# Out-projection by token halves and an early start of the gate and up products

## What was changed

In layer 0, the out-projection takes the latents' tiles first, over all four chunks of w_out, and then the context's tiles, for which the four chunks are streamed and split again. The latents' residual and LayerNorms are placed under the context's half of the out-projection. The turn of tile 2 is placed between the last two tiles' matmuls and that of tile 3 behind them. The first three weight chunks of gate and up (`fg` 0, `fu` 0, `fg` 1) are then multiplied with the latents' 256 columns; after that the context's tiles are turned, and the same three chunks are multiplied with the context's 256 columns. All further chunks run over 512 columns as before. `fg` 1 has banks 4 and 5 of its own; a semaphore `y_read` counts the residuals that have read their banks. In layer 1 the order stays.

```diff
         v = w["w_out"][l].rearrange("(g k p) n -> g p k n", k=4, p=P)
-        for dh in range(2):
-            for kk in range(2):
-                chunks.append((("out", l, dh, kk), [(0, (4, 512), v[kk, :, :, dh * 512:(dh + 1) * 512])]))
+        for half in OUT_HALVES[l]:
+            for dh in range(2):
+                for kk in range(2):
+                    chunks.append((("out", l, half, dh, kk), [(0, (4, 512), v[kk, :, :, dh * 512:(dh + 1) * 512])]))
...
+OUT_HALVES = ((1, 0), (1,))
...
-        ln_uses = [(0, 1, range(TT)), (0, 2, range(TT)), (1, 1, range(TT)), (1, 2, range(2, TT))]
+        ln_uses = [(0, 1, range(TT)), (0, 2, (2, 3, 0, 1)), (1, 1, range(TT)), (1, 2, range(2, TT))]
...
+        def out_bank(l, t, dh):
+            if l == 0 and t < 2:
+                return 2 + 2 * dh + t
+            return 4 - 4 * dh + t % 2
...
                 pe.wait_ge(mod_done, mod_at[(l, 11)] + 1)
-                for dh in range(2):
-                    for kk in range(2):
-                        v = split_chunk(("out", l, dh, kk), (4, 512))
-                        pe.wait_ge(mlo_ok, 4 * l + 2 * kk + 2)
-                        if dh == 1:
+                for half in OUT_HALVES[l]:
+                    for dh in range(2):
+                        if half == 1 and dh == 1:
                             pe.wait_ge(g_mul, 16 * l + 16)
-                        for i, t in enumerate(range(t0[l], TT)):
-                            cols = slice(t * P, (t + 1) * P)
-                            for k in range(4):
-                                last = kk == 1 and k == 3
-                                kc = 4 * kk + k
-                                mm3(psum[:, 4 - 4 * dh + i, :], (m_hi[:, kc, cols], m_lo[:, kc, cols]),
-                                    [x[:, k, :] for x in v], start=(kk == 0 and k == 0), stop=last,
-                                    sig=y_mm if last else None, free=w_used if t == TT - 1 and k == 3 else None)
+                        if half == 0 and dh == 1:
+                            pe.wait_ge(y_read, 2)
+                        for kk in range(2):
+                            v = split_chunk(("out", l, half, dh, kk), (4, 512))
+                            pe.wait_ge(mlo_ok, 4 * l + 2 * kk + 2)
+                            for t in (2 * half, 2 * half + 1):
+                                cols = slice(t * P, (t + 1) * P)
+                                for k in range(4):
+                                    last = kk == 1 and k == 3
+                                    kc = 4 * kk + k
+                                    mm3(psum[:, out_bank(l, t, dh), :], (m_hi[:, kc, cols], m_lo[:, kc, cols]),
+                                        [x[:, k, :] for x in v], start=(kk == 0 and k == 0), stop=last,
+                                        sig=y_mm if last else None, free=w_used if t % 2 and k == 3 else None)
+                                if half == 0 and dh == 1 and kk == 1:
+                                    turn_tile(1, t, 2 + t)

             def dense_mixer():
+                first = [(0, 0), (0, 1), (1, 0)]
+
+                def gate_up(fp, m, cols, end):
+                    v = split_chunk((("fg", "fu")[m], fp), (KD, 256))
+                    for i in range(2):
+                        if fp >= 1 and (fp, m) not in first:
+                            pe.wait_ge(fa_done, 2 * fp - 1 + i)
+                        for k in range(KD):
+                            last = k == KD - 1
+                            mm3(psum[:, (4 if (fp, m) == (1, 0) else 2 * m) + i, cols],
+                                [x[:, k, i * P:(i + 1) * P] for x in v], (h_hi[:, k, cols], h_lo[:, k, cols]),
+                                start=(k == 0), stop=last, sig=(fg_mm, fu_mm)[m] if last and end else None,
+                                free=w_used if last and i == 1 and end else None)
+
+                pe.wait_ge(ht_act, tiles_before[1] + 2)
+                pe.wait_ge(ht_dve, tiles_before[1] + 2)
+                pe.wait_ge(y_read, 4)
+                gate_up(0, 0, slice(CTX, NTOK), False)
+                pe.wait_ge(y_read, 6)
+                gate_up(0, 1, slice(CTX, NTOK), False)
+                pe.wait_ge(y_read, 8)
+                gate_up(1, 0, slice(CTX, NTOK), False)
+                for t in range(2):
+                    turn_tile(1, 2 + t, t)
                 pe.wait_ge(ht_act, tiles_before[2])
                 pe.wait_ge(ht_dve, tiles_before[2])
+                for fp, m in first:
+                    gate_up(fp, m, slice(0, CTX), True)
                 for fp in range(FT // 2):
-                    for m, kind in enumerate(("fg", "fu")):
-                        v = split_chunk((kind, fp), (KD, 256))
-                        for i in range(2):
-                            if fp >= 1:
-                                pe.wait_ge(fa_done, 2 * fp - 1 + i)
-                            for k in range(KD):
-                                last = k == KD - 1
-                                mm3(psum[:, 2 * m + i, :], [x[:, k, i * P:(i + 1) * P] for x in v],
-                                    (h_hi[:, k, :], h_lo[:, k, :]), start=(k == 0), stop=last,
-                                    sig=(fg_mm, fu_mm)[m] if last else None, free=w_used if last and i == 1 else None)
+                    for m in range(2):
+                        if (fp, m) not in first:
+                            gate_up(fp, m, slice(0, NTOK), True)
                         if m == 0 and 3 <= fp < 9:
...
-                turn_tiles(2 * l + 1)
+                if l:
+                    turn_tiles(2 * l + 1)
...
                 split_hi(q_out + 3)
+                if l == 1:
+                    norm_chain(3)
+                else:
+                    n, at = stats_before[1], tiles_before[1]
+                    for q in range(q_out + 4, q_out + 7):
+                        split_hi(q)
+                    std(n)
+                    split_hi(q_out + 7)
+                    std(n + 1)
+                    split_hi(q_ffn)
+                    std(n + 2)
+                    std(n + 3)
+                    modulate(0, 2, 2, at)
+                    split_hi(q_ffn + 1)
+                    modulate(0, 2, 3, at + 1)
+                    split_hi(q_ffn + 2)
+                    for i in range(4):
+                        std(n + 4 + i)
+                    modulate(0, 2, 0, at + 2)
+                    modulate(0, 2, 1, at + 3)
+
                 if l == 0:
-                    split_hi(q_ffn)
-                    split_hi(q_ffn + 1)
-                norm_chain(2 * l + 1)
-
-                if l == 0:
-                    split_hi(q_ffn + 2)
                     for fp in range(FT // 2):
                         for f in (2 * fp, 2 * fp + 1):
                             act.wait_ge(fg_mm, f + 1)
                             if f >= 2:
                                 act.wait_ge(fa_done, f - 1)
-                            act.activation(ff_b[:, f % 2, :], psum[:, f % 2, :], ACT.Sigmoid).then_inc(fg_sig, 1)
+                            act.activation(ff_b[:, f % 2, :], psum[:, (4 if fp == 1 else 0) + f % 2, :], ACT.Sigmoid).then_inc(fg_sig, 1)
...
-            def residual(t, dh, y, gate):
+            def residual(t, dh, y, gate, read=None):
...
+                if read is None:
+                    link(ins)
+                else:
+
+                    ins.then_inc(y_read, 1)
+                    dve.wait_ge(y_read, read)
...
                 split_lo(q_out + 3)
+
+                def add_mixer(t, dh):
+                    n = (0 if t >= 2 else 4) + 2 * dh + t % 2 + 1
+                    dve.wait_ge(y_mm, 8 * l + n)
+                    residual(t, dh, psum[:, out_bank(l, t, dh), :], gate1, n if l == 0 else None)
+
+                if l == 1:
+                    add_mixer(2, 0)
+                    add_mixer(3, 0)
+                    dve.wait_ge(ln_in, 32 * 3)
+                    norm_chain(3, lambda t: add_mixer(t, 1))
+                else:
+                    n, at = stats_before[1], tiles_before[1]
+                    split_lo(q_out + 4)
+                    add_mixer(2, 0)
+                    add_mixer(3, 0)
+                    split_lo(q_out + 5)
+                    add_mixer(2, 1)
+                    add_mixer(3, 1)
+                    dve.wait_ge(ln_in, 32)
+                    norm_a(1, 2, 0, n)
+                    split_lo(q_out + 6)
+                    norm_a(1, 3, 1, n + 1)
+                    split_lo(q_out + 7)
+                    norm_b(1, 2, 0, n + 2)
+                    split_lo(q_ffn)
+                    norm_b(1, 3, 1, n + 3)
+                    add_mixer(0, 0)
+                    add_mixer(1, 0)
+                    modulate(0, 2, 2, at)
+                    split_lo(q_ffn + 1)
+                    modulate(0, 2, 3, at + 1)
+                    add_mixer(0, 1)
+                    add_mixer(1, 1)
+                    norm_a(1, 0, 2, n + 4)
+                    split_lo(q_ffn + 2)
```

(41 more changed lines are left out.)

## The program it belongs to

```python
merged = g_a * (attn @ w_ao) + g_f * (four @ w_fo)
y = merged @ w_out                                        # out-projection, 1024 x 1024
x = layer_norm(ALPHA * x + gate1 * y) * ln1_g + ln1_b     # per token
h = layer_norm(x) * (1 + scale2) + shift2                 # per token
f = (silu(h @ w_ff_gate) * (h @ w_ff_up)) @ w_ff_down     # d_ff = 2816, dense in layer 0
```

## Where the time went without the edit

| what | value |
|---|---|
| time, median of 3 runs | 2322.19 us (2321.89 to 2324.41) |
| profiled execution, its own time | 2319.48 us |
| its span | 2317.6 us |
| TensorE busy, share of the span | 2081.4 us, 90% |
| VectorE, ScalarE, GpSimd busy | 963.1, 743.9, 595.3 us |
| TensorE busy from 530 to 570 us | 0.00, 2.08, 2.42 and 3.37 us in the four stretches of 10 us |
| VectorE busy in the same stretches | 9.68, 8.99, 9.39 and 4.03 us |

### Profiler output for the unedited kernel

How to read it: one execution, slowest core, us unless ns; L and a number is a source line. 1 busy time by engine, 2 the same in 40 slices (tenths; PEclk the granted TensorE clock), 3 DMA queues, 4 the chain that set the end, 5 groups by cost and what they waited for, 6 DMA issues and landing times.

```text
span 2317.6 us, 33019 instructions
## 1 busy us (share of the span) xinstructions
PE 2081.4 (90%) x13045; PEld 1426.2 (62%) x13045; DVE 963.1 (42%) x1446; ACT 743.9 (32%) x1003; POOL 595.3 (26%) x342
## 2 busy tenths in 40 slices
PE   6988889993999999988788589999999999999886
PEld 3454467772877778854576456666565666666654
DVE  2244531247122346744324654333443333445555
ACT  2035532233122234234433232233332222334442
POOL 0012322250022224112224013333212333233341
PEclk8999999995999999999899689999999999999997
DMA  7310115440245435411176068999968999989993
GB/s 272 95 41 21 35 48 189 146 160 20 92 151 194 146 127 187 157 41 37 37 236 236 23 263 338 404 400 418 386 262 330 395 397 422 388 324 409 419 421 145
DMA packets 156702, 510.64 MB, mean 220 GB/s; under 512 B 8428, under 2 KB 72044, under 8 KB 113412
## 3 DMA queue, kind: packets, MB, share of 16 engines
q1 hardware_dynamic: 156548, 508.50, 57.7%
HBM read 507.42 MB, written 1.05 MB: 219 GB/s over the span
## 4 chain that ended last, share of the span: by engine, by line
PE 73%; issue 8%; DVE 8%; POOL 5%; DMA 4%; ACT 2%; SPq 0%; DVEq 0%; POOLq 0%; ACTq 0%
PE psum L835 70%; POOL w_lo L2686 3%; POOL reg_p L2661 1%; PE psum L1119 1%; DMA ring<-in_w_mod 1%; DVE stat L2231 1%; DMA e_ring<-in_experts 1%; DVE reg_q L2224 1%; DMA ring<-in_w_ao 1%; ACT w_hi L1608 1%; DMA ring<-in_w_out 0%; DMA ring<-in_w_in 0%; DVE w_lo L2028 0%; PE psum L1508 0%; PE psum L926 0%
## 5 line engine op out<-in xcount | busy, mean ns | idle before, releaser
L2686 POOL TENSOR_TENSOR w_lo<-e_ring,w_hi 128x512 fp32r<-128x512 f32 x92 | 215.9, 2348 | 535.3 <-PE psum L835 334.8
L2638 POOL TENSOR_TENSOR w_lo<-ring,w_hi 128x512 fp32r<-128x512 f32 (+1 forms) x84 | 197.3, 2350 | 579.6 <-ACT w_hi L1608 579.5
L835 PE MATMUL psum<-e_ring,reg_q 128*32 128x128 f32 (+3 forms) x4272 | 304.0, 333 | 11.6 <-DVE reg_q L2555 3.3
L2028 DVE TENSOR_TENSOR w_lo<-ring,w_hi 128x1536 fp32r<-128x1536 f32 (+1 forms) x84 | 152.3, 1818 | 351.9 <-ACT w_hi L1608 351.8
L1608 ACT ACTIVATE w_hi<-ring 128x2048 fp32r<-128x2048 f32 (+1 forms) x84 | 153.6, 1831 | 361.2 <-DMA ring<-in_w_in 80.7
L835 PEld LDWEIGHTS psum<-e_ring,reg_q 128*32 128x32 f32 (+1 forms) x4272 | 182.5, 120 | 117.6 <-issue 65.5
L2028 DVE TENSOR_TENSOR w_lo<-e_ring,w_hi 128x1536 fp32r<-128x1536 f32 x92 | 172.3, 1877 | 156.3 <-PE psum L835 134.8
L1932 ACT ACTIVATE w_hi<-e_ring 128x2048 fp32r<-128x2048 f32 x92 | 175.8, 1911 | 175.4 <-DMA e_ring<-in_experts 167.2
L835 PE MATMUL psum<-h_hi,w_hi 128*128 128x512 f32 x352 | 140.3, 398 | 5.5 <-issue 5.5
L835 PE MATMUL psum<-reg_q 96*128 96x512 f32 (+4 forms) x300 | 127.1, 550 | 18.7 <-ACT reg_v L1773 10.1
L835 PE MATMUL psum<-e_more,reg_q 128*64 128x256 f32 (+3 forms) x1328 | 140.4, 401 | 0.0
(11 more groups left out here) (306 smaller groups left out, 3702.4 us busy)
## 6 DMA issues: line engine op xcount, KB each, us to landing
e_ring<-in_experts SPq DMA_DIRECT2D x240, 1024.0 KB, 9.8
e_more<-in_experts SPq DMA_DIRECT2D x96, 1024.0 KB, 9.6
ring<-in_w_mod SPq DMA_DIRECT2D x48, 1024.0 KB, 8.5
ring<-in_w_in SPq DMA_DIRECT2D x22, 1024.0 KB, 5.3
ring<-in_w_ff_down SPq DMA_DIRECT2D x22, 1024.0 KB, 5.0
ring<-in_w_ff_gate SPq DMA_DIRECT2D x11, 1024.0 KB, 5.4
ring<-in_w_ff_up SPq DMA_DIRECT2D x11, 1024.0 KB, 5.7
ring<-in_w_ao SPq DMA_DIRECT2D x8, 1024.0 KB, 5.5
```

The lines of the kernel that those rows point to most:

```text
L835: ins = pe.matmul(o, lhs, rhs, start=start, stop=stop, **kw)
L2028: return dve.tensor_tensor(dst, src, hi.bitcast(F32), ALU.subtract)
L2638: pool.tensor_tensor(w_lo[:, n % SLOTS, a:size], ring[:, n % SLOTS, a:size], w_hi[:, q % HIS, a:size].bitcast(F32), ALU.subtract).then_inc ...
L2686: pool.tensor_tensor(lo_slot[slot][:, LO_DVE:SLOT], e_slot[slot][:, LO_DVE:SLOT], w_hi[:, (n_split + t) % HIS, LO_DVE:SLOT].bitcast(F32), ...
```

## Measured

The kernel now needs 0.6% less time.

The changed kernel takes 2307.63 us (median of five runs, 2305.56 to 2310.50), the kernel before, run beside it, 2321.89 us (2317.39 to 2324.41). The ratio is 0.994 with a 95% interval from 0.9925 to 0.9955, some 14 us less.

A forecast was written before the change was run, and what follows sets the result against it. TensorE was taken to wait for VectorE's LayerNorms after the out-projection. With the rest of three blocks starting at about 574 us as before and 19 us remaining instead of 32, the gain was 13 to 14 us: 2308.8 us, range 2304 to 2315.

The forecast's parts named there:

- wait for the last part of m_lo: Out-projection: w_out's second contraction half wants m_lo at 489.8 us, there at 494.0, a stall of 4 us.
- early products begin: Gate and up, layer 0: the latents' 256-column matmuls start near 542 us, after turn, modulation, copy and low part.
- early products, length: Latents' matmuls of three gate and up blocks: from near 542 to near 562 us, 2 us of that low clock.
- two rounds of turn, modulation and copy: Context's tiles, behind the latents' matmuls: 11 to 12 us before the rest of the three blocks.
- the context's products begin: Rest of the three blocks, on the context's columns: starts at about 574 us, as before.
- the context's products, length: Rest of the three blocks: 19 us remain instead of 32, with the same clock loss as the latents' part.
- the three blocks whole, in the kernel before: Three weight blocks of gate and up, 144 matmuls over 512 columns: about 32 us.
- the 256-column matmuls: Gate and up in two parts: 0.13 us per matmul, taken from layer 1, 19 + 19 us for three blocks.
- The low clock at each start: Start of each 256-column part of gate and up: a loss of 2 us each.
- The wait behind the early products: Context's tiles: normalised by 560 us but turned only behind the latents' matmuls, which end near 562 us.
- The way to slower: Both 256-column parts stay at low clock: some 37 us more, kernel about 2342 us; chance of slower 0.03.
- the second stream of w_out: Out-projection: w_out streamed again needs a block each 5.4 us, which the splitting engines can supply.

## Looking back

### Why the prediction was right

**The main cause: half of three blocks' work moved into TensorE's pause.** After the out-projection TensorE used to wait some 46 us for the LayerNorms with four turns in them. The change runs 144 of the three blocks' matmuls there, over the latents' 256 columns. Behind the context's LayerNorms 19.8 us of these blocks are left instead of 34.8 us (124.5 - 89.7). From the start of the out-projection to the end of the third block the kernel now takes 111.3 us instead of 124.5, 13.2 us less, and the time went from 2321.89 to 2307.63 us. With the early products alone taken out, and all else of the change kept, that stretch took 123.5 us and the kernel 2323.65 us (ratio to before 1.0014, interval 0.9999 to 1.003): 12.2 of the 13.2 us belong to the early products, 1.0 us to the earlier LayerNorms.

**The sum: 13 to 14 us were forecast, at 2308.8 us.** The forecast let the rest of the three blocks start as before and take 13 us less. It started 91.44 - 89.65 = 1.8 us later and took 34.8 - 19.8 = 15.0 us less, which makes 13.2 us. That these two errors of about 2 us cancelled is luck; the mechanism is not. The single steps were off by up to 2.6 us. Counted from the start of the out-projection:

| step of the prediction | forecast | measured |
|---|---|---|
| wait for the last part of m_lo | 4 us | 4.0 us |
| low clock after that wait | not counted | 2.6 us |
| out-projection and one turn end | 49 | 51.5 |
| early products begin | 58 | 60.2 |
| early products, length | 20 us | 18.6 us |
| two rounds of turn, modulation and copy | 11 to 12 us | 12.5 us |
| the context's products begin | 90 | 91.4 |
| the context's products, length | 19 + 2 us | 19.8 us |
| the three blocks whole, in the kernel before | 32 + 2 us | 34.8 us |

**The term that was left out: a pause inside the out-projection also lowers the clock.** I counted the 4 us in which TensorE waits for m_lo, the low part of the out-projection's input. Behind them the granted clock was 0.51 for 5.7 us, and 13 matmuls started 0.43 us apart instead of 0.226, which is 13 x 0.2 = 2.6 us more. Both are on the path: with the latents' half taken by contraction halves (and one weight split moved ahead of the last part of the merged input), so that nothing waits there, the out-projection ran 44.8 us at a clock of 1.00, ended 6.9 us earlier, and the third block ended at 105.3 instead of 111.3; the kernel took 2302.97 us. The Trainium skill's page "TensorE: Matmul & The Clock Gate", section "What's actually happening", names two levels of TensorE's clock, 1.2 and 2.4 GHz, and puts the lower one behind idleness. The trace agrees: 0.43 us apart at a granted clock of 0.51 behind the pause, 0.226 us at 1.00.

**The terms that were too large: the 256-column matmuls.** I took 0.13 us each from a stretch of layer 1; back to back at the high clock they start 0.120 us apart, so that 144 need 17.3 us. The low clock at each start cost 1.3 us in the early products and 2.5 us in the context's, where 2 us each were counted; in a second profile of the same kernel it was 2.5 and 2.1 us.

**The wait behind the early products was named rightly.** The forecast had the context's tiles ready before the early matmuls end and turned only behind them. The context's first tile is normalised at 565.8 us, and its turn starts at 568.9 us, after the last early matmul. The second tile needs the first one's banks, so two rounds follow each other. With that turn put into the middle of the third block, the context's products began 3.0 us earlier and the third block ended 3.1 us earlier. The Trainium skill's page "TensorE: Matmul & The Clock Gate", section "Step-by-step: what each phase is for", says that matmuls stay in program order; the 3.1 us between 565.8 and 568.9 agree.

**The way to slower did not come.** It had the clock stay low through both 256-column parts, 37 us more. It was low for the first 13 and the first 26 matmuls of 144, and then high. The forecast also had the splitting engines keep up with the second stream of w_out. Within the out-projection they did: from 505.3 to 537.0 us TensorE was busy for 31.70 of 31.70 us. But the stream is not free: in the chain of waits from m_lo to the early products, three of its low-part splits on VectorE (2.88, 1.67 and 1.75 us) stand between the steps of the latents' residuals and LayerNorms. No run takes them out, so what they cost in the end is not shown.

**What scatters.** The start of the out-projection lay between 484.6 and 490.0 us in six profiles, though no edit but one touches anything ahead of it, and that one began at 485.2 us. Two profiles compared by absolute moments would have shown a gain some 5 us too small here. What follows the three blocks scatters too, though the forecast let it shift unchanged: from their end to the first matmul of layer 1's experts it took 744.2 us before and 746.2 and 746.0 us in two profiles after, and from there to the end 964.3 us before and 960.7 and 961.3 after. Why stays open. So the times are a coarser witness than the 13.2 us of the stretch: they fell by 14.3 us beside one set of runs of the kernel before, and by 10.8 us (2321.07 to 2310.26) beside another.

### What to carry to other kernels

When an engine waits for a chain of work that covers all rows, look for the part of its own next work that needs only some of them: in an otherwise empty pause a smaller matmul with a worse rate still gained 12 us. Reordering the producers alone gained next to nothing (the start moved from 89.7 to 88.0 us), since the last tiles' LayerNorms and turns still set it. After such a move, read the trace for what is newly in line ahead of the next step (a turn behind the early matmuls, 3 us) and for inputs that are now wanted earlier than they are made (m_lo, 4 us and 2.6 us of low clock).

### What the runs showed of the hardware

- A single pause of 4.0 us in TensorE's work was enough for the low clock: 0.51 over the next 5.7 us, a price of 2.6 us on top of the pause.
- Halving the columns does not halve a matmul's spacing. At the high clock it went from 0.226 us (512 columns) to 0.120 us (256), and weight loads were then in flight all the time (18.70 of 18.70 us). The low clock costs the small ones a little less: 0.213 against 0.120 us, where the large ones go from 0.226 to 0.43 us.
- Eight transposes of 128x128 took 0.89 us right behind matmuls at the high clock (granted 1.00) and 1.95 us after a pause (granted 0.50).
